# Encoder layer on eight cores: GpSimd's share of the elementwise work moved, FFN products between the cross-attention output chunks, and the last down projection split 768 + 256

## What was changed

- Additions of squares in the first half of the first tile go from GpSimd to VectorE, and every other cast from VectorE to ScalarE. Casts of the first tile's second half and of the cross-attention output all go to ScalarE.
- The rotation (`rope`) reads the swapped halves from PSUM in two VectorE products of 64 partitions instead of two ScalarE copies and one product; for three heads of the first tile's second half the copies stay and the product goes to GpSimd.
- The window attention's probabilities are scaled on ScalarE instead of GpSimd; those of cross-attention on VectorE alone. The scaling order of final chunks beside the next tile's q/k/v is changed.
- In the first tile the second half's first two q projections stand ahead of its `finish`.
- In `cross`, each of four groups of output chunks of the second half is followed by 16 matmuls of the first two FFN blocks on the first half; both `finish` calls move into the FFN.
- The last down projection takes 512 + 256 tokens, then the last 256, with 13 of 16 weight pieces kept in the free space of `kT`, `Vt` and `hT`; the final norm follows in these parts.

Core of the diff:

```diff
-    def finish(accs, dst, n=HW, more=()):
+    def finish(accs, dst, n=HW, also=None):
...
-    def rope(src, N, col0, out, blocks=False):
+    def rope(src, N, col0, out, blocks=False, swap=False):
         sl = rn[0] % 2
         rn[0] += 1
         tA = rtmp[:, 2 * sl, 0:N]; tB = rtmp[:, 2 * sl + 1, 0:N]
-        act(tB[0:64, :], src[64:128, :], AF.Copy)
-        act(tB[64:128, :], src[0:64, :], AF.Copy)
+        if swap:
+            act(tB[0:64, :], src[64:128, :], AF.Copy)
+            act(tB[64:128, :], src[0:64, :], AF.Copy)
         tt(tA, src, cosT[:, col0:col0 + N], ALU.mult)
-        tt(tB, tB, sinT[:, col0:col0 + N], ALU.mult)
+        if swap:
+            tt(tB, tB, sinT[:, col0:col0 + N], ALU.mult, "pool")
+        else:
+            tt(tB[0:64, :], src[64:128, :], sinT[64:128, col0:col0 + N], ALU.mult)
+            tt(tB[64:128, :], src[0:64, :], sinT[0:64, col0:col0 + N], ALU.mult)
         if blocks:
             tA = tA.rearrange("p (a b) -> p a b", b=128); tB = tB.rearrange("p (a b) -> p a b", b=128)
-        tt(out, tA, tB, ALU.add, "pool")
+        tt(out, tA, tB, ALU.subtract if swap else ALU.add, "pool")
...
-            cast(hT[:, 0, c, :], xT[:, 0, c, :], 0, c, "dve")
-            st0.add(xT[:, 0, c, :], "pool")
+            cast(hT[:, 0, c, :], xT[:, 0, c, :], 0, c, "act" if c % 2 else "dve")
+            st0.add(xT[:, 0, c, :], "dve")
...
+        bq = []
+        for h in range(2):
+            bq.append(proj(wq[h], hk(1)))
+            wfree()
         finish(st1.accs(), rstd[:, 1, :])
         finish([accH], rstdH, 128)
         rope_tables(HW, HW, rstd[:, 1, :])
         columns(rstd[:, 1, :], 4, rcol[:, 4:8], sqS[:, 3, :])
+        v_out(vb)
         for g in range(2):
             rope(bank(b1[g]), HW, HW, kT[:, g, HW:T])
             bfree(b1[g])
-        v_out(vb)
+        for h in range(2):
+            q_rope(bq[h], h, 1)
         rope_tables(T, 128, rstdH)
         columns(rstdH, 1, rcol[:, 8:9], sqS[:, 3, :])
+        act(Vt[:, 8, :], bank(bh)[:, 256:512], AF.Copy, scale=rcol[:, 8:9])
         for g in range(2):
             rope(bank(bh)[:, g * 128:(g + 1) * 128], 128, T, kT[:, g, T:T + 128])
         bfree(bh)
-        v_out(vh)
         tt(rH2, rstdH[:, 0:1], rstdH[:, 0:1], ALU.mult)
-        for h in range(2):
-            b = proj(wq[h], hk(1))
-            wfree()
-            q_rope(b, h, 1)
...
-                ts(Pb[:, sl, h, 0:nk], Sb[:, sl, h, 0:nk], st_r[:, s4, h:h + 1], ALU.mult, "pool")
+                act(Pb[:, sl, h, 0:nk], Sb[:, sl, h, 0:nk], AF.Copy, scale=st_r[:, s4, h:h + 1])
...
-                ts(Pc[:, sl, n, :], Ec[:, sl, n, :], st_r[:, s4, n:n + 1], ALU.mult, "pool" if n % 2 else "dve")
+                ts(Pc[:, sl, n, :], Ec[:, sl, n, :], st_r[:, s4, n:n + 1], ALU.mult)
...
-                cast(hT[:, hf, c, :], x, 2, c, "dve" if c % 4 == 0 else "act")
-                new[hf].add(x, "dve" if c % 4 == 1 else "pool")
+                cast(hT[:, hf, c, :], x, 2, c, "act")
+                new[hf].add(x, "dve" if c % 3 == 1 else "pool")
...
+        bs = [balloc() for _ in range(4)]
         for q in range(4):
             co(1, 4 * q, 4)
-            if q == 2:
-                finish(new[0].accs(), rstd[:, 0, :])
-        return new
-
-    def ffn(it, sts):
+            ws = ffn_weight(q)
+            for k in range(16):
+                mm(bank(bs[q]), ws[:, k, :], hT[:, 0, k, :], k == 0, k == 15)
+        return new, bs
+
+    ffn_ws = []
+
+    def ffn_weight(q):
+        if q == 0:
+            ffn_ws.clear()
+        ffn_ws.append(wF(("up" if q % 2 else "gate", q // 2)))
+        return ffn_ws[q]
+
+    def ffn(it, sts, bs0):
...
+        def keep(lst, fg, c0):
+            for i, v in enumerate(lst):
+                dst = v.rearrange("p a b -> p (a b)")
+                dma("pool", dst, wp_d[PIDX[("down", fg, c0 + i)], :, 0:FGROUPS[fg] * 128], sb_writes=[dst])
+
+        cache = []
         for fg, nb in enumerate(FGROUPS):
             f0 = FSTART[fg]
             j0 = 0
             final = fg + 1 == len(FGROUPS)
             if final and not last:
                 x_issue(4)
+            if final and last:
+                cache = [view(kv_lo + i * nb * 256, BF16, (nb, 128)) for i in range(4)]
+                cache += [view(h_lo + i * nb * 256, BF16, (nb, 128)) for i in range(9)]
+                keep(cache[:4], fg, 0)
             if fg == 0:
-                ws = [(wF(("gate", j)), wF(("up", j))) for j in range(2)]
-                for hf in range(2):
-                    bs = [balloc() for _ in range(4)]
-                    for k in range(16):
-                        for i in range(4):
-                            mm(bank(bs[i]), ws[i // 2][i % 2][:, k, :], hT[:, hf, k, :], k == 0, k == 15)
-                    if hf == 0:
-                        finish(sts[1].accs(), rstd[:, 1, :])
-                    for j in range(2):
-                        act_mul(bs[2 * j], bs[2 * j + 1], j, hf)
-                wfree(4)
+                bs1 = []
+                for q in range(4):
+                    bs1.append(proj(ffn_ws[q], hk(1)))
+                    wfree()
+                    if q == 1:
+                        for hf in range(2):
+                            finish(sts[hf].accs(), rstd[:, hf, :])
+                    if q == 2:
+                        act_mul(bs0[0], bs0[1], 0, 0)
+                        act_mul(bs0[2], bs0[3], 1, 0)
+                for j in range(2):
+                    act_mul(bs1[2 * j], bs1[2 * j + 1], j, 1)
                 j0 = 2
             for jj in range(j0, nb):
                 bg = proj2(wF(("gate", f0 + jj)), hk)
...
                     act_mul(bg[hf], bu[hf], jj, hf)
             if final and not last:
                 x_issue(2)
+            if final and last:
+                keep(cache[4:], fg, 4)
             rest = [lambda k: aT[:, k, 0, :], lambda k: aT[:, k, 1, :]]
             if not final:
                 for c in range(16):
...
                 return {"scales": scales, "rstd": final_rstd,
                         "chunks": [lambda i=i: final_chunk(it, i // 16, i % 16, finr[:, i // 16, :], i % 2) for i in range(32)]}
             else:
+                QW = HW // 2
+                nc_ = len(cache)
                 st = stat_pair(SQ4)
+                sA = Stat({"dve": acc[:, 1, 0:QW], "pool": accB[:, 1, 0:QW]}, Squares([a[:, 0:QW] for a in st[1].ring.slots]))
+                wt = []
+                for c in range(16):
+                    w = cache[c] if c < nc_ else wF(("down", fg, c))
+                    wt.append(w)
+                    b = [balloc(), balloc()]
+                    for k in range(nb):
+                        mm(bank(b[0]), w[:, k, :], aT[:, k, 0, :], k == 0, k == nb - 1)
+                        mm(bank(b[1])[:, 0:QW], w[:, k, :], aT[:, k, 1, 0:QW], k == 0, k == nb - 1)
+                    st[0].add(resid(b[0], c, 0), "dve" if c % 2 else "pool")
+                    xa = xT[:, 1, c, 0:QW]
+                    tt(xa, bank(b[1])[:, 0:QW], xa, ALU.add)
+                    bfree(b[1])
+                    sA.add(xa, "pool" if c % 2 else "dve")
+                    act(xa, xa, AF.Copy, scale=gain(3, c))
+                accs0, accsA = st[0].accs(), sA.accs()
+                sB = Stat({"pool": accB[:, 1, QW:HW]}, Squares([xr[:, i, 0:QW] for i in range(4)]))
                 tail = []
-                for hf in range(2):
-                    for c in range(16):
-                        b = proj(wF(("down", fg, c)), rest[hf], KC=nb)
-                        wfree()
-                        x = resid(b, c, hf)
-                        if hf == 1 and c >= 14:
-                            act(xr[:, c - 14, :], x, AF.Square)
-                            tail.append(xr[:, c - 14, :])
-                        else:
-                            st[hf].add(x, "dve" if c % 2 else "pool")
-                        if hf == 1:
-                            act(x, x, AF.Copy, scale=gain(3, c))
-                        if hf == 1 and c == 13:
-                            st[1].ring.flush()
-                        if hf == 1 and c == 14:
-                            merge(st[1].accs())
-                            act(warm, epsb, AF.Ln)
-                        if hf == 1 and c == 0:
-                            finish(st[0].accs(), rstd[:, 0, :])
-                        if hf == 1 and c >= 1:
-                            final_chunk(it, 0, c - 1, rstd[:, 0, :], 0)
-                final_chunk(it, 0, 15, rstd[:, 0, :], 0)
+                rp = None
+                for c in range(16):
+                    b = balloc()
+                    for k in range(nb):
+                        mm(bank(b)[:, 0:QW], wt[c][:, k, :], aT[:, k, 1, QW:HW], k == 0, k == nb - 1)
+                    xb = xT[:, 1, c, QW:HW]
+                    tt(xb, bank(b)[:, 0:QW], xb, ALU.add)
+                    bfree(b)
+                    if c >= 14:
+                        sl = xr[:, c - 14, QW:HW]
```

(100 more changed lines are left out.)

## What the kernel has to compute

```python
h = rms_norm(x, g_mix)
q, k, v, cu, cb, cc, gl = split(h @ w_in)     # 8 q heads, 2 kv heads of 128; conv 1024; gates 2 x 2048
y_attn = windowed_gqa_sink(rope(q), rope(k), v, sink) @ w_attn_out
y_conv = (cb * short_conv_centred(cc * cu, conv_w)) @ w_conv_out
g_a, g_c = split(sigmoid(gl + b_gate))
x = x + (g_a * y_attn + g_c * y_conv) @ w_o
x = x + memory_cross_attention(rms_norm(x, g_cross), rms_norm(mem, g_mem), w_cq, w_ckv, w_co)  # 4 heads
hf = rms_norm(x, g_ffn)
x = x + (silu(hf @ w_gate) * (hf @ w_up)) @ w_down      # hidden width 5632
return rms_norm(x, g_final)
```

## The kernel as it stood

| | before |
|---|---|
| median of 3 runs | 3623.65 us (3620.62 to 3682.92) |
| profiled execution: its time / span of its slowest core | 3619.57 us / 3618.4 us |
| TensorE matmul (PE) busy | 3489.6 us, 96% |
| VectorE (DVE), ScalarE (ACT), GpSimd (POOL) busy | 1249.9, 751.7, 1012.5 us |
| PE matmuls of the main helper (L326) | 16324, 3469.3 us busy: 0.213 us of busy time each |
| PE idle in 0 to 220 us, by 20 to 40 us stretches | 15.4, 7.7, 6.0, 7.7, 7.2, 4.6, 0, 2.1, 10.6, 6.1 us |
| DMA share in 20 to 40 and 40 to 60 us | 1.01, 1.00 |

### Profiler output for the unedited kernel

The page is one execution under the profiler, slowest core; times in us unless marked ns, Lnnn a source line. Parts: engine busy times, 40 slices in busy tenths (PEclk is TensorE's granted clock), DMA queues, the critical chain, the costliest instruction groups (busy, mean ns, idle before and its releaser), DMA issues.

```text
span 3618.4 us, 47054 instructions; the slowest of 8 cores (3604.1 to 3618.4 us)
## 1 busy us (share of the span) xinstructions
PE 3489.6 (96%) x16820; PEld 1609.4 (44%) x16820; DVE 1249.9 (35%) x1950; ACT 751.7 (21%) x1435; POOL 1012.5 (28%) x1099
## 2 busy tenths in 40 slices
PE   5799999999999999999999999999989999999997
PEld 2345444444444444444444444444434444444443
DVE  5565333326312121211666643332451211211125
ACT  3433111135200000000344331112450000000013
POOL 5455100014321122022545530001242202211223
PEclk8899999999999999999999999999999999999998
DMA  7434544473444444444765344446325444444458
GB/s 181 70 66 81 105 76 76 76 157 53 76 76 73 79 76 75 77 77 80 147 142 106 65 83 78 77 78 146 65 36 99 74 78 77 77 75 79 77 95 180
DMA packets 107795, 322.54 MB, mean 89 GB/s; under 512 B 12464, under 2 KB 16944, under 8 KB 107568
## 3 DMA queue, kind: packets, MB, share of 16 engines
q0 software_dynamic: 74304, 263.36, 44.0%
q1 hardware_dynamic: 33264, 56.19, 5.4%
HBM read 566.04 MB, written 16.78 MB: 161 GB/s over the span
## 4 chain that ended last, share of the span: by engine, by line
PE 92%; ACT 2%; DVE 2%; SPq 1%; issue 1%; POOL 1%; DMA 0%; DVEq 0%; ACTq 0%; POOLq 0%
PE ps L326 92%; ACT arena L341 2%; DVE arena L344 2%; SPq L367 1%; PE ps L329 1%; POOL arena L344 1%; DVE arena L348 0%; DVE arena L355 0%; ACT L341 0%; DMA arena<-xT 0%; DVEq L144 0%; ACTq L144 0%; POOL arena L367 0%; DVE arena L361 0%; ACT ps L341 0%
## 5 line engine op out<-in xcount | busy, mean ns | idle before, releaser
L326 PE MATMUL ps<-arena 128*128 128x512 bf16 (+4 forms) x16324 | 3469.3, 375 | 113.4 <-DVE arena L344 57.2
L326 PEld LDWEIGHTS ps<-arena 128*128 128x128 bf16 (+1 forms) x16324 | 1580.0, 99 | 1983.2 <-issue 222.4
L344 DVE TENSOR_TENSOR arena<-ps,arena 128x512 f32<-128x512 f32 (+4 forms) x1230 | 775.5, 662 | 2218.3 <-PE ps L326 1242.4
L341 ACT ACTIVATE arena<-arena 128x512 f32<-128x512 f32 (+4 forms) x935 | 566.7, 638 | 2563.1 <-DVE arena L344 2349.4
L367 POOL DMA_DIRECT2D arena<-wp x512 | 282.1, 551 | 2076.2 <-PE ps L326 2037.4
L344 POOL TENSOR_TENSOR arena<-arena 128x512 f32<-128x512 f32 (+3 forms) x419 | 546.3, 1310 | 451.7 <-ACT arena L341 283.8
L344 DVE TENSOR_TENSOR arena<-arena 128x512 f32<-128x512 f32 (+4 forms) x321 | 210.2, 661 | 77.9 <-ACT arena L341 36.1
L348 POOL TENSOR_SCALAR arena<-arena 128x384 bf16<-128x384 f32 (+1 forms) x160 | 183.9, 1159 | 70.5 <-DVE arena L358 49.5
L341 ACT ACTIVATE arena<-ps 64x512 f32<-64x512 f32 (+4 forms) x192 | 128.0, 689 | 123.3 <-PE ps L329 55.2
L348 DVE TENSOR_SCALAR arena<-arena 128x512 bf16<-128x512 f32 (+3 forms) x169 | 105.2, 654 | 24.5 <-DMA arena<-xT 15.3
L352 DVE SCALAR_TENSOR_TENSOR arena<-arena 128x1024 f32<-128x1024 f32 (+1 forms) x64 | 79.7, 1256 | 22.5 <-ACT arena L341 20.8
(11 more groups left out here) (8 smaller groups left out, 5.7 us busy)
## 6 DMA issues: line engine op xcount, KB each, us to landing
arena<-wp POOLq DMA_DIRECT2D x400, 512.0 KB, 5.7
arena<-xT SPq DMA_DIRECT2D x128, 256.0 KB, 13.3
arena<-wp POOLq DMA_DIRECT2D x64, 480.0 KB, 5.1
arena<-wp POOLq DMA_DIRECT2D x48, 448.0 KB, 6.4
outT<-arena SPq DMA_DIRECT2D x64, 256.0 KB, 4.5
arena<-cs SPq DMA_DIRECT2D x4, 576.0 KB, 11.1
arena<-memT SPq DMA_DIRECT2D x16, 128.0 KB, 3.4
arena<-xT SPq DMA_DIRECT2D x16, 64.0 KB, 5.9
```

The costliest lines, as they stand in the source:

```text
L326: pr.add("pe", lambda e: e.matmul(out, lhsT, rhs, start=start, stop=stop), reads=[lhsT, rhs], writes=[out])
L341: pr.add("act", lambda e: e.activation(out, in_, func, **kw), reads=rd, writes=wr)
L344: pr.add(eng, lambda e: e.tensor_tensor(out, in0, in1, op), reads=[in0, in1], writes=[out])
```

## Measured

The edit hardly moved the run time (-0.29%).

The changed kernel took 3613.61 us (median of 10 runs, from 3609.84) against 3624.89 us for the kernel before in the same series: a ratio of 0.9971, 95% interval 0.9959 to 0.9983. By the ratio that is 10.5 us (the medians differ by 11.3), where 34 us were forecast; 3613.6 us is at the upper edge of the range. Executions and cores that ran at a disturbed, lower clock are left out of every ratio, and of the means of the experiments.

A forecast was written before the change was run, and what follows sets the result against it. TensorE was taken to bound the kernel; gains of 18 us (cross-attention), 12 (start), 2 (second tile's start) and 2 net (end) sum to 34 us, giving 3590 us, range 3566 to 3614.

The forecast's parts named there:

- TensorE bounds the kernel: Whole kernel: TensorE is busy 96% of the span, so only its idle or slow-clock time, about 129 us, can be won.
- The FFN products fill the hole of 10 us: Cross-attention, once per tile: 64 matmuls (13.6 us) moved into the hole win 9 us per tile, 18 us in all.
- The prediction's own counter-case: ScalarE holds TensorE at cross chunks, the hole moves, clock drops, start lengthens, narrow matmuls cost 10 us: 3638 us.
- ScalarE becomes a second limit: Cross-attention: 32 chunks cost ScalarE 44 us against 41 us of 192 matmuls, so 9 us per tile was taken of about 10.
- A quarter of the start's 49 us of waits: Up to 230 us: of TensorE's waits, 29.8 us for VectorE's tensor operations and 19.1 for weights, 12 us come back.
- The second tile's start: Rotations leave ScalarE and fewer final chunks sit beside the attention there: 2 us won.
- 6 us off the tail: Last 19 us of the kernel: scaling and storing 256 tokens instead of 512 saves 6 us.
- 4 us back for 448 narrow matmuls: End: 256-column matmuls at 0.129 us against 0.107 for half a 512; 4 of the 10 us charged, net gain 2 us.

## Looking back

### Why the prediction was wrong

The direction was right and the size was not: 34 us were forecast, and 10.5 us came (ratio 0.9971; medians 3624.89 and 3613.61 us). That the time still lies inside the range, 0.4 us from its edge, is luck: two stages gave 10.4 us more than forecast, for 36.7 us that three others failed to give. The main cause is the order of GpSimd's queue in cross-attention. The change moved the `finish` of both halves behind the first FFN weight releases, and the last additions of squares, which are recorded when `finish` asks for them, fell behind the two weight loads that those releases issue. The loads wait for TensorE, the additions for the loads, TensorE for the additions: 5.67 us in each tile, and some 3 us more in the second tile by a granted clock of 0.80 after it. With nothing but these additions recorded ahead of the releases the wait was gone, the ratio to the kernel before fell from 0.9971 to 0.9928 (15.6 us), and the two cross-attention stages were 8.4 and 9.8 us shorter.

Step by step:

- **TensorE bounds the kernel; only its idle and slow-clock time can be won.** Right. The stretches in which TensorE had no idle time to speak of, 2200.8 us of the span, changed by 0.3 us, although GpSimd's busy time fell by 204 us and VectorE's sums of two SBUF tiles of 512 went from 904 to 802 ns. Alone such a sum took 0.68 us in the mean in both kernels, and beside a running GpSimd operation 1.22 us (before) and 1.13 us (after); 63 of 152 ran so before and 33 of 126 after. On the Trainium skill's page "SBUF — State Buffer", section "SBUF: two separate sides", VectorE, in an operation with two SBUF inputs, and a GpSimd operation that reads SBUF share a port pair that one of them locks for its whole instruction; the trace agrees with it, but off the path the shorter sums bought nothing.
- **The FFN products fill the hole of 10 us in each cross-attention stage; 18 us.** This step failed; the two stages got 4.1 and 4.6 us longer. I read the hole as time for which work was missing, and did not ask what its wait was for. It was for a `finish`, and the change kept that wait and put it elsewhere. The products ran without a gap (170 matmuls in 39.55 us) and the wait reappeared behind them. Taking the products out again, with both `finish` calls where they had been, made it slower still (0.25%, a wait of 10.2 us), so the fill is sound and the queue order is not. The prediction's own counter-case had the hole only move and the clock drop with it, but put that to ScalarE; the hole went with ScalarE's work untouched. The Trainium skill, page "PSUM — Partial Sum Buffer", section "Engine vs sequencer instructions", says that GpSimd's queue is a strict FIFO; the chain here shows it: projection's end, load 0.53 us, additions 1.28 and 1.26 us, merge 1.67 us, and TensorE's sum only then.
- **ScalarE becomes a second limit and costs 1 us a tile.** Mis-sized, and not ScalarE's alone. I set ScalarE's casts and squares against all matmuls of the stage; but the waits are in the part before the fill, beside the last heads' exponentials and scalings, where VectorE was busy 22.9 and ScalarE 21.7 of 25 us already before the change. TensorE's waits there grew from 6.5 to 10.8 us, by 0.6 us of waits that ScalarE ended and 3.7 that VectorE ended (in the first tile from 5.0 to 8.9 us, by 2.5 and 1.4). With the old division of that work put back they were 6.0 us, and the stages 5.0 and 6.8 us shorter. How much of it each of the two engines costs stays open.
- **A quarter of the start's 49 us of waits (for VectorE's tensor operations and for weights) come back; 12 us.** 2.0 us came, and TensorE's idle time there even rose, 66.2 to 69.2 us. Waits for weights fell only from 19.1 to 15.0 us and all those for VectorE from 39.6 to 23.9, but those for ScalarE rose from 8.7 to 17.0 and 10.6 for GpSimd came new. The latter, for the sums over the memory, could be taken away by asking for them two products later: that won 4 to 5 us of the stage, and the rest went to other engines. So this stage has several limits close together, and a quarter of one list of waits was no measure of it.
- **The second tile's start, 2 us.** 7.3 us came: the longest wait there, 4.2 us for ScalarE, became one of 1.6 us for VectorE, and the idle time fell from 14.5 to 10.2 us. No run isolated which of the edits did it.
- **The end: 6 us off the tail, 4 us back for 448 narrow matmuls.** 7.1 us came. The narrow matmuls cost nothing extra: while they alternate with wide ones TensorE made 125 in 20.00 us, and 62.5 of 512 columns at 0.213 us and as many at half of that are 20.0 us. The 0.129 us a piece that I charged is no price at full clock: of those 400 in the kernel before some 350 stand 0.109 us apart, and some 40 at a lowered clock 0.13 to 0.21 us; the rest of it are the ends of short groups. TensorE's one wait of 3.5 us in the last group became 1.6 and 0.3 us, and the time from its last matmul to the end fell from some 15.4 to 11.5 us.

Cross-attention and the start were forecast too well by 36.7 us together, the two others too low by 10.4; with the 0.3 us of the stretches between that is the difference of the traces (34 us forecast, 7.4 us in the traces).

What stays open: the products, the early additions and the old division of work were not run together, so it is not shown that their gains add.

### What to carry to other kernels

A hole under a wait is not filled by putting work into it: first find what the wait is for, and follow that through the queue of every engine on its way, instruction by instruction. Work that is recorded late (a ring that is emptied on demand) must be recorded before anything in the same queue that waits for the consumer; here one added loop that empties the rings earlier was worth more than the whole change (15.6 us against 10.5). And when work is moved off an engine, look at how busy the receiving engine is in that very stretch, not over the span: VectorE was at 35% of the span and at 22.9 of 25 us where it mattered.

### What the hardware showed

A wait of 5.67 us of TensorE, which had been busy for 39.55 of 40 us, cost more than itself: the granted clock was 0.80 in the 15 us behind it, 0.50 (1.2 GHz) in their first 6 us and 0.99 in the rest, and the 50 matmuls made there would have taken 11.7 us at the spacing of the full clock. Matmuls of 256 columns, each with its own weight load, ran at half the price of 512 columns at full clock (0.109 and 0.216 us), without a loss that the rows show. A VectorE sum of two SBUF tiles took 0.68 us alone and 1.13 to 1.22 us beside a running GpSimd operation.
